# A decoder block on eight cores: four weight pairs multiplied phase by phase at the head, and the second phase's squares added on VectorE

## The edit

Four pairs instead of three are multiplied at the head: pairs 0 and 1 with phase 0, pairs 0 and 1 with phase 1, pairs 2 and 3 with both, then all four with phase 2 and with phase 3. Pieces 1 to 7 are issued earlier, after other quarters of x, and parts of x's third and fourth phases wait for pieces 4 to 7. Only phase 0's squares are summed quarter by quarter on TensorE; VectorE adds those of phase 1 as it did those of 2 and 3. ScalarE loads its tables once more for each switch. The convolutions, which came from pair 3 on (two after pair 3, then one after each, two after the last), come from pair 4 on, as `convs` says. The table of taps is loaded after the last quarter of x.

```diff
-    order = [(0, 0), (0, 1), (1, 0), (1, 1), (0, 2), (1, 2), (2, 0), (2, 1), (2, 2), (0, 3), (1, 3), (2, 3)]
-    order += [(j, h) for j in range(3, NJ) for h in range(NP)]
+    order = [(0, 0), (1, 0), (0, 1), (1, 1), (2, 0), (2, 1), (3, 0), (3, 1)]
+    order += [(j, h) for h in (2, 3) for j in range(4)]
+    order += [(j, h) for j in range(4, NJ) for h in range(NP)]
+
+    convs = {4: [0], 5: [1, 2], 6: [3, 4], 7: [5, 6]}
...
-            e.wait_ge(x_add, 3 * (h - 2) + 3)
-            e.wait_ge(x_std, h - 1)
+            e.wait_ge(x_add, 3 * (h - 1) + 3)
+            if h >= 2:
+                e.wait_ge(x_std, h - 1)
...
+        for q in range(4):
+            xsum4(0, q)
+            gg4(0, 0, q)
+        gv(0, 0)
+        for j, h in order[1:16]:
+            gg(j, h)
+            gv(j, h)
+            if j == 0:
+                xsum(h)
         e.wait_ge(x_std, 4)
-        for j in range(3, NJ):
+        for j in range(4, NJ):
             for h in range(NP):
                 gg(j, h)
             for h in range(NP):
                 gv(j, h)
-            if j == 3:
-                conv_b(0)
-            conv_b(j - 2)
-        conv_b(6)
+            for i in convs[j]:
+                conv_b(i)
...
-        for n, h, q in ((1, 0, 1), (2, 1, 1), (1, 2, 0), (1, 2, 2), (1, 3, 0), (1, 3, 2), (2, 3, 3)):
+        for n, h, q in ((1, 0, 1), (1, 0, 2), (1, 0, 3), (1, 1, 1), (1, 1, 2), (2, 1, 3), (2, 3, 3)):
             e.wait_ge(d_x[h][q], 16)
             for i in range(n):
                 load()
...
-        e.wait_ge(x_ss, 2)
+        e.wait_ge(x_ss, 3)
         for i in range(4):
             diag(i)
...
+        XGATE = {(2, 0): 4, (2, 1): 5, (2, 3): 6, (3, 0): 7}
...
-                if h == 2 and q < 2:
-                    e.wait_ge(d_w[2 + q], 16)
+                if (h, q) in XGATE:
+                    e.wait_ge(d_w[XGATE[h, q]], 16)
                 e.dma_start(out=xT[:, h, 4 * q:4 * q + 4, :], in_=x_d[:, h, 4 * q:4 * q + 4, :]).then_inc(d_x[h][q], 16)
-        e.wait_ge(d_w[6], 16)
+        e.wait_ge(d_x[3][3], 16)
         e.dma_start(out=tab, in_=tab_d.rearrange("p (g e) -> p g e", g=32)).then_inc(d_tab, 16)
```

More of the change, by code:

```diff
@@ L895, in xsquare @@
             e.wait_ge(d_x[h][q], 16)
-            if h < 2:
-                if h:
-                    e.wait_ge(x_sp, q + 1)
+            if h == 0:
                 out = xsr[q]
             elif q == 0:
-                e.wait_ge(x_sp, 8)
+                e.wait_ge(x_sp, 2)
+                if h == 3:
+                    e.wait_ge(x_ss, 1)
                 out = xacc[h % 2]
             else:
-                n = 3 * (h - 2) + q - 1
+                n = 3 * (h - 1) + q - 1
+                e.wait_ge(x_sp, 4 if n else 3)
                 if n >= 2:
@@ L923, in xstd @@
         def xstd(h):
-            if h < 2:
-                e.wait_ge(x_sp, 4 * h + 4)
+            if h == 0:
+                e.wait_ge(x_sp, 4)
             else:
-                e.wait_ge(x_ss, h - 1)
+                e.wait_ge(x_ss, h)
             e.activation(out=rq[:, h, :], in_=bank[6 + h % 2][:, 0:TP], func=AF.Sqrt, bias=epsr, scale=1.0 / D).then_inc(x_std, 1)
@@ L946, in evict_b, with sig_n @@
             e.activation(out=vsq[j % 2], in_=vpre[:, j, :, :].rearrange("p g t -> p (g t)"), func=AF.Square).then_inc(v_sq, 1)
+        def sig_n(n):
+            sig_b(*order[n])
         for q in range(4):
@@ L950, in scalar_program @@
         table(0, AF.Sqrt)
-        for q in range(2):
+        xstd(0)
+        table(1, AF.Sigmoid)
+        sig_n(0)
+        xsquare(1, 0)
+        sig_n(1)
+        for q in range(1, 4):
             xsquare(1, q)
-        xstd(0)
-        for q in range(2, 4):
-            xsquare(1, q)
+        table(2, AF.Sqrt)
         xstd(1)
[L957 to L960, removed]
+        table(3, AF.Sigmoid)
+        for n in range(2, 6):
+            sig_n(n)
         xsquare(2, 0)
-        sig_b(1, 1)
         xsquare(2, 1)
         again(2, 1)
+        sig_n(6)
         xsquare(2, 2)
+        sig_n(7)
         xsquare(2, 3)
         again(2, 3)
-        table(2, AF.Sqrt)
-        for q in range(2):
-            xsquare(3, q)
+        table(4, AF.Sqrt)
         xstd(2)
-        table(3, AF.Sigmoid)
-        sig_b(0, 2)
+        table(5, AF.Sigmoid)
+        sig_n(8)
+        xsquare(3, 0)
+        xsquare(3, 1)
+        again(3, 1)
+        sig_n(9)
         xsquare(3, 2)
-        sig_b(1, 2)
+        sig_n(10)
         xsquare(3, 3)
-        sig_b(2, 0)
-        again(3, 1)
-        sig_b(2, 1)
         again(3, 3)
-        table(4, AF.Sqrt)
+        sig_n(11)
+        table(6, AF.Sqrt)
         xstd(3)
-        table(5, AF.Sigmoid)
-        sig_b(2, 2)
-        for j in range(3):
+        table(7, AF.Sigmoid)
+        for j in range(4):
             sig_b(j, 3)
@@ L995, in scalar_program @@
             umask(j)
[L996 to L999, removed]
+            for i in convs[j]:
+                evict_b(i)
         def zsilu(j):
@@ L1171, in glu, with pair @@
                                    op0=ALU.add, op1=ALU.mult).then_inc(gv_dve, 1)
+        def pair(n):
+            gate_b(*order[n])
+            glu(*order[n])
         for q in range(4):
             xgain(0, q)
-        for q in range(2):
+        xinv(0)
+        pair(0)
+        xgain(1, 0)
+        pair(1)
+        for q in range(1, 4):
             xgain(1, q)
[L1177 to L1180, removed]
+            xadd(1, q)
         xinv(1)
[L1182 to L1185, removed]
+        for n in range(2, 6):
+            pair(n)
         xgain(2, 0)
-        gate_b(1, 1)
-        glu(1, 0)
+        pair(6)
         xgain(2, 2)
-        glu(1, 1)
-        for q in range(1, 4):
-            xadd(2, q)
+        xadd(2, 1)
+        pair(7)
+        xadd(2, 2)
+        xadd(2, 3)
+        xinv(2)
+        pair(8)
         xgain(3, 0)
-        xinv(2)
-        gate_b(0, 2)
-        glu(0, 2)
+        pair(9)
         xadd(3, 1)
-        gate_b(1, 2)
-        glu(1, 2)
+        xgain(3, 2)
+        pair(10)
         xadd(3, 2)
-        gate_b(2, 0)
         xadd(3, 3)
[L1203 to L1207, removed]
+        pair(11)
         xinv(3)
[L1209 to L1212, removed]
+        for n in range(12, 16):
+            pair(n)
+        for j in range(4, NJ):
             for h in range(NP):
```

## The computation

```python
n = rmsnorm(h, g_mix)
proj = jnp.einsum("bsd,dc->bsc", n, w_in)
a_h, a_b, a_c, glu_v, glu_g, gate_a, gate_b = jnp.split(proj, cuts, axis=-1)
u = (glu_v + bv) * jax.nn.sigmoid(glu_g + bg)
v = causal_depthwise_conv(u, conf_dw_w) + conf_dw_b   # 31 taps, 1024 channels
v = jax.nn.silu(layernorm(v, conf_ln_g, conf_ln_b))
# then the other mixer, the merge, w_o, SwiGLU, the per-layer gate, the last norm
```

## Where the time went without the edit

| | before |
|---|---|
| median of the timed runs | 1859.02 us (lowest 1858.75) |
| the profiled execution, its own time | 1857.69 us |
| its span, slowest core | 1856.1 us |
| PE busy | 1824.9 us (98%) |
| DVE, ACT, POOL busy | 637.2 (34%), 352.0 (19%), 535.1 us (29%) |
| chain that ended last | PE 95%, DMA 2%, DVE 1%, issue 1% |

### One profiled run, no edit

How to read it: one execution, slowest core, us unless ns; L and a number is a source line. 1 busy time by engine, 2 the same in 40 slices (tenths; PEclk the granted TensorE clock), 3 DMA queues, 4 the chain that set the end, 5 groups by cost and what they waited for, 6 DMA issues and landing times.

```text
span 1856.1 us, 26188 instructions; the slowest of 8 cores (1850.9 to 1856.1 us)
## 1 busy us (share of the span) xinstructions
PE 1824.9 (98%) x9574; PEld 947.6 (51%) x9574; DVE 637.2 (34%) x979; ACT 352.0 (19%) x610; POOL 535.1 (29%) x564
## 2 busy tenths in 40 slices
PE   7899999999999999999999999999999999999997
PEld 5788666544444444444444444444444444444566
DVE  4522355422222222135213321422232132224786
ACT  4523002111111113320000000000000000026555
POOL 1477512112211224441221122112102211237433
PEclk9999999999999999999999999999999999999999
DMA  8754544533444349776345333533543453430513
GB/s 194 160 96 81 86 77 92 94 68 69 79 87 85 69 80 193 148 124 122 52 88 91 66 71 69 100 60 68 103 69 59 89 90 53 86 69 12 92 69 114
DMA packets 60397, 165.81 MB, mean 89 GB/s; under 512 B 8944, under 2 KB 23408, under 8 KB 60272
## 3 DMA queue, kind: packets, MB, share of 16 engines
q0 software_dynamic: 36720, 133.71, 42.0%
q1 hardware_dynamic: 22736, 29.64, 5.3%
q10 hardware_dynamic: 816, 0.79, 0.1%
HBM read 285.14 MB, written 8.39 MB: 158 GB/s over the span
## 4 chain that ended last, share of the span: by engine, by line
PE 95%; DMA 2%; DVE 1%; issue 1%; ACT 0%; SPq 0%; POOL 0%; POOLq 0%; DVEq 0%; ACTq 0%
PE bank L400 65%; PE bank L625 16%; PE bank L604 6%; PE bank L679 5%; PE bank L437 2%; DMA big<-x_ph 2%; DMA big<-wflat 1%; DVE big L1362 0%; SPq L1426 0%; DVE big L1147 0%; DVE bank L1353 0%; DVE bank L1367 0%; ACT big L1083 0%; DVE big L1151 0%; DVE big L1367 0%
## 5 line engine op out<-in xcount | busy, mean ns | idle before, releaser
L400 PE MATMUL bank<-big 128*128 128x512 bf16 (+4 forms) x6292 | 1240.7, 357 | 1.1 <-DVE big L1147 1.1
L400 PEld LDWEIGHTS bank<-big 128*128 128x128 bf16 x6292 | 618.4, 98 | 599.3 <-issue 2.5
L625 PE MATMUL bank<-big 128*128 128x512 bf16 x1408 | 318.3, 379 | 0.0
L739 POOL DMA_DIRECT2D big<-wflat x253 | 139.6, 558 | 366.2 <-PE bank L400 304.1
L848 POOL TENSOR_TENSOR big<-big 128x512 f32<-128x512 f32 x88 | 111.0, 1261 | 445.5 <-ACT big L1051 445.5
L625 PEld LDWEIGHTS bank<-big 128*128 128x128 bf16 x1408 | 137.7, 98 | 166.2
L1051 ACT ACTIVATE big<-big 128x512 f32<-128x512 f32 x88 | 55.4, 630 | 785.7 <-DVE big L1332 785.6
L1344 DVE TENSOR_TENSOR big<-big,bank 128x512 f32<-128x512 f32 x192 | 131.8, 687 | 169.3 <-PE bank L400 169.1
L1335 DVE TENSOR_TENSOR big<-bank,big 128x512 bf16<-128x512 f32 x88 | 60.8, 691 | 242.9 <-PE bank L400 232.3
L1332 DVE TENSOR_TENSOR big<-bank,big 128x512 f32<-128x512 f32 x88 | 60.8, 691 | 233.3 <-PE bank L625 233.1
L679 PE MATMUL bank<-big 128*128 128x384 bf16 (+1 forms) x768 | 119.0, 308 | 0.0
(11 more groups left out here) (117 smaller groups left out, 809.0 us busy)
## 6 DMA issues: line engine op xcount, KB each, us to landing
big<-wflat POOLq DMA_DIRECT2D x254, 512.0 KB, 6.8
big<-x_ph SPq DMA_DIRECT2D x16, 528.0 KB, 14.2
big<-x_res SPq DMA_DIRECT2D x16, 512.0 KB, 5.2
out<-big SPq DMA_DIRECT2D x8, 768.0 KB, 3.7
big<-big SPq DMA_DIRECT2D x128, 16.5 KB, 3.6
big<-big SPq DMA_DIRECT2D x128, 16.0 KB, 3.1
out<-big SPq DMA_DIRECT2D x2, 512.0 KB, 3.2
out<-big ACTq DMA_DIRECT2D x3, 256.0 KB, 4.4
```

Of the source, the lines that this page charges most:

```text
L400: r = e.matmul(out, lhsT=l, rhs=rh, start=(i == 0), stop=(i == n - 1))
L625: r = e.matmul(bank[tt][:, :], lhsT=w[:, kc, :], rhs=hg(kc)[:, half[tt]], start=(kc == 0), stop=(kc == 15))
L739: e.dma_start(out=slots[SLOT_OF[i]], in_=w_d[:, i * SLOT:(i + 1) * SLOT]).then_inc(d_w[SLOT_OF[i]], 16)
```

## On the chip

The kernel now needs 0.59% more time.

The changed kernel takes 1869.01 us (median of 5 runs, 1867.89 to 1870.84) against 1859.02 us before: a ratio of 1.0059 with a 95% interval of 1.0045 to 1.0072, 10 to 11 us slower. The eight cores of one run differ by some 6 us, so besides the kernel's time, which is that of the slowest core, medians of the eight cores of the profiled execution are given: before 1853.0 us, after 1864.8 us.

The account below looks back on a forecast made before the run. From 80 us TensorE was taken never to rest, so the end moves only with the opening: 12 us for late GpSimd tables less 8.5 us head gain, net +3.5, giving 1862 us, 8 times in 10 between 1854 and 1867.

Parts of the forecast that it names:

- The head's gain of 8.5 us: Head, up to the fourth pair done (100.4 us before): expected to end 8.5 us earlier, of 16 us at most.
- The sum: Head: idle 0.8, 5.7 and 1.1 us, low clock 2.4, fewer square sums 5.8; 16 us at most, 8.5 expected.
- GpSimd's chain: Behind the head: diagonal tables (8.4 us) and two sums (2.34 each) per convolution; last tables at 200.4 - G, 188.3 before.
- G: The head's gain in us, expected to be 8.5, by which the later times of GpSimd's chain move earlier.
- Five rounds of 14 us: GpSimd's chain after the second convolution's eviction at about 139 - G: five rounds without pause, last tables at 200.4 - G.
- Its last tables were done at 188.3 us, just when TensorE reached them: Kernel before: GpSimd's chain began at 106.8 us and delivered its last tables at 188.3, with TensorE arriving just then.
- 12 - G: Net loss from TensorE waiting for GpSimd's last tables before the eighth convolution, less the head's gain: +3.5 us.
- The right sign: Whole kernel: forecast slower by a net 3.5 us; chance of staying within 2% 0.97, slower by over 2% 0.02.

## Review

### Why the prediction missed

The forecast was 1862 us, 3.5 us slower than before, with 1854 to 1867 as its range: 12 us lost because GpSimd's diagonal tables come late, less 8.5 us gained at the head. The changed kernel took 1869.0 us, 10 to 11 us slower (1.0059), for two causes of nearly equal size. First, the head got longer: VectorE's list has a product that waits for a late weight piece ahead of the scalings of x's second phase. Moving the scalings ahead of it (ScalarE's squares along with them) brought the end of pair 3 from 102.1 to 96.8 us (medians of eight cores) and the kernel from 1869.0 to 1866.9 us. Second, the convolutions were slid one pair back, so that GpSimd's tables come late and TensorE waits at the last two convolutions. The kernel before with only that slide was 5.1 us slower between the end of pair 3 and the first product with w_o, and the changed kernel with only its eighth convolution moved 3.4 us later took 1864.7 us. With both mends it took 1861.0 us, against 1859.0 before.

**The head's gain of 8.5 us: this step failed.** Measured: 5.5 us lost, 102.1 against 96.6 us. The sum took 16 us, all of TensorE's idle time, its low clock and 5.8 us of removed sums, and put only waits for loads against it, 7.5 us between 24 and 34 us, because the second and third weight pieces share the DMA with x's second phase. Those waits came, at the time that was expected and no longer than charged: 4.5 to 6.7 us a core for weight pieces.

Two terms the sum put at nothing. TensorE waited another 3.4 us (median core) for VectorE's scalings, because VectorE served its list in order: on the slowest core it idled for 4.2 us in front of the product that waited, and quarters of x that had landed at 23.5 to 33.7 us were scaled at 38.4 to 42.9 us, the later ones each behind an add of squares of 1.25 us, the work that the change had moved to VectorE. And TensorE ran longer at the lower clock, which up to the end of pair 3 cost 5.2 us (median core; half of its busy time at the lower level) against 1.9 before; on the slowest core sixteen matmuls took 3.68 instead of 1.96 us. In all TensorE idled for 11.9 us between 20 us and the end of pair 3, where it had idled for 5.5 (median core).

**The 14 us between the forecast and the measured head fall in two.** VectorE's order made 5.3 of them, as the run with the scalings first shows. The other 8.7 are the gain that did not come even then: pair 3 was done at 96.8 us, as before. In that run TensorE had 5 us less to do from 20 us on, but idled for 10.1 us instead of 5.5, 5.2 to 6.7 us of it waiting for weight pieces, and lost 1.2 us more by the clock. So the work that was taken from TensorE came back as waiting. With the first four products and their loads put back as well, it ended the head at 96.6 us, the pieces costing it 1.7 to 3.3 us and VectorE some 3. The DMA share between 20 and 40 us was 1.04 and 0.90 in the profiles of these two runs, against 0.78 before. Whether the amount to be loaded sets this end was not tried.

**GpSimd's chain: right.** The prediction had this chain of tables and sums start at 121 - G, idle until 139 - G and end at 200.4 - G, G being what the head gains. On the slowest core G was -4.1, and 1.6 us of another wait came on top: the formula gives 126.7, 144.7 and 206.1 us, and the trace has 127.0, 145.4 and 205.8. ("Five rounds of 14 us" from 139 would end at 209; the 200.4 counts the last, of two tables, as the short one that it is.) With the old head, where G is nearly nothing, the last tables came at 200.4 us.

**"Its last tables were done at 188.3 us, just when TensorE reached them": wrong, by 7 us.** No working is given for that moment. TensorE's row of before at this place is

```profile
170.47 59.71 PE L400 MATMUL bank<-big 128*128 128x264 bf16 x422
```

It begins with the second half of the last pair (gv, 7.2 us), and two convolutions and the first three products of the other mixer follow. TensorE came to the eighth convolution's last two quarters at 194.5 and 195.5 us, and their tables had been ready at 186.2 and 188.3. The 7 us that were missed are just the length of that gv, which the sum may have left out. With this time to spare "12 - G" should have been 5 - G, and the kernel before with only the slide did lose 5.1 us, some 4 us in waits and the rest by the lower clock behind them. With the head as it turned out, 5 + 5.5 = 10.5 us, which is what was measured.

**The right sign was luck.** The two wrong terms, 14 us too good for the head and 7 us too bad for the slide, half cancelled. With the slide alone put right, the same sum would have forecast a kernel faster by 3.5 us.

**What was not foreseen:** the u of pairs 0 to 3 are now finished within 8 us of one another, and SyncE issues their regrouping at some 0.6 us per DMA, 64 DMAs in a row. Pair 4's products wait for the first of them, 0.3 to 1.6 us on four of eight cores.

### What to carry to other kernels

VectorE served its list in order here, so before a load is pulled ahead, read the lists of the engines that stand between it and the bottleneck: an operation that waits for the late load blocks everything listed behind it, however long its own data has been there. When work is slid to a later place, compute for each of its suppliers the slack to the point of use, with every piece of the bottleneck's work in between; here the eighth convolution had two suppliers, GpSimd's tables and the regrouping by DMA, and with the second convolution moved up the tables were in time and the regrouping 3.3 to 6.9 us late, so that the kernel took 1869.9 us and nothing was won. What did end the wait was to give the bottleneck 3.4 us of other ready work first. And work that is taken from an engine is a gain only where that engine doesn't wait for data next: here it came back as waiting for weight pieces.

### What the hardware showed

- Between 24 and 50 us TensorE of the changed kernel's slowest core idled for 5.9 us in short pauses, and its granted clock was 0.55 from 24 to 30 us, 0.59 to 40 us and 0.66 to 50 us; sixteen matmuls took 3.68 us there and 1.96 from 49.94 us on. The Trainium skill, "TensorE: Matmul & The Clock Gate", section "What's actually happening", names the two levels as 1.2 and 2.4 GHz; 3.68 and 1.96 us for sixteen equal matmuls agree. The idle time alone does not tell the level: with the scalings first, between 30 and 40 us, one core idled for 2.7 us at a granted clock of 1.00 and another for 2.0 us at 0.51.
- VectorE idled for 4.18 us in front of an operation that waited, with scalings ready behind it. The Trainium skill, "TensorE: Matmul & The Clock Gate", in the table that opens the page, calls the queues of ScalarE, VectorE and GpSimd strictly first in, first out, and this agrees.
- A regroup DMA of 16.5 KB took 8.50 us to land when two weight pieces of 512 KB had been issued 1 us before it, against a median of 2.7 us and at most 7.4 in the kernel before.
- The eight cores' spans of one execution lay 6 us apart (1862.3 to 1868.5 us), all of it from before the product with w_o, and the kernel's time is the slowest one's. With the scalings first, the slowest core of the profiled execution lost 3.6 us behind that point, where the others lost nothing. A gain of 5.3 us in the median core's head came out as only 2.2 us in the kernel's median time, while the median core's time fell by 4.5 us.
